# A four-layer streaming encoder: the next pre-norm per token tile, gating matmuls one chunk later, and another order in the attention units

## The chip, the cores and the metric

One Trainium2 chip, all 8 cores. Each core takes one of the 8 new streams (2048 frames) and two of the 16 running streams (2 × 16 frames); the weights are the same for all, and the cores exchange nothing. The metric is the device time of the slowest core, in microseconds.

## The reference

Four layers on rows of width 1024. A layer is `x += post_norm(mixer(pre_norm(x)))`, then `x += post_norm(swiglu(pre_norm(x)))`, with RMSNorm over the 1024 channels (eps 1e-6) and an FFN of width 2816.

```python
def rms_norm(x, g):
    xf = x.astype(jnp.float32)
    y = xf * lax.rsqrt(jnp.mean(xf * xf, axis=-1, keepdims=True) + EPS)
    return (y * g.astype(jnp.float32)).astype(x.dtype)
```

- Even mixer: one projection to 2560 columns. Head group A is gMLP gating over chunks of 128 positions: `u * (tril(W_s) LN(v) + b)` with a 128 × 128 matrix for each of four groups. Group B is a gated causal convolution of width 3. Both go through one output projection.
- Odd mixer: one projection to 2048 columns. Group C is trailing pooling over windows 2, 4, 8 and 16 with a linear map for each group. Group D is attention of each 64-frame chunk to itself and the 8 chunks before it, 8 heads of width 64, with a clipped relative bias. Running streams attend to 512 cached rows and their own 16.

Beside the two outputs, histories, caches and the normalised v rows are returned.

## The kernel before

**Layout.** Activations are kept with channels on the partitions: X (128 × 8 blocks × 1056 tokens, float32) and HY (the same shape, bf16). A stream is done in two passes of 1024 tokens. A pass has token tiles of 512; pass 1 has a third tile of 32 tokens, the running streams. All larger intermediates are slices of one buffer AR of 44 pages.

**Order and waits.** Nothing is scheduled: helpers (`mm`, `tr`, `act`, `tt`, `stt`, ...) append operations to one list, and each engine runs its own in the order in which they were emitted. An operation names keys that it reads and writes; it waits for the last writer of each, and a writer also for its readers. A key of AR is a whole page, `("AR", p)`. Matmuls do not wait for earlier matmuls. Since helpers make all operations, most rows of a profile stand on L235 (`mm`), L238 (`tr`), L241 (`act`), L244 (`tt`) or L253 (`stt`), and are told apart by their names. Weights come by 512 KB DMAs on POOL's queue, constants and outputs on SP's.

**PSUM.** Eight banks: 0 to 3 for projections ("mm"), 4 and 5 "aux", 6 and 7 in turn for the sums of squares ("st"). Attention uses them as it likes: three banks of scores for each of two units, ps6 and ps7 for outputs.

**Norms.** `pre_norm` (L429) takes the tiles in turn: 8 Squares of X on ScalarE into four SQ buffers, 8 matmuls with a ones matrix that add them up over channels and spread the sum over all partitions (`ps<-SQ,onesb`), Ln and Exp on ScalarE for the reciprocal root, and 8 operations on VectorE that write HY. `dense_out_residual` (L441) is the output projection of mixer (KC = 8) and FFN (KC = 22) with post-norm and residual. For each tile, 8 blocks of KC matmuls; after each, a Square and a scaled copy to FB on ScalarE; the ones-matmul of a block is held back by one block. Then Ln and Exp, and on VectorE 8 pairs: FB times the root, X plus FB. The sequence at a boundary is so: output matmuls of all tiles, then `pre_norm` of all tiles, then the next phase, from L985 and L995.

**Gating** (L576 to L597). For each chunk of 128 positions: 16 projection matmuls (`ps<-WST,HY`), bn_stats, Ln, Exp, normalise into LT, gain into VNt, then 12 matmuls, of which 4 are `ps<-WsT,AR` and 8 add the bias (BSH, BSL), and a copy. VNt has two buffers, both in one page:

```python
            VNt = [pg(23)[:, i * 512:(i + 1) * 512] for i in range(2)]
            kVN = kpg(23)
```

**Attention** (L724 to L814). A unit is 64 queries (16 in a running stream) and 4 heads: 16 chunks × 2 units for each of 2 odd layers and 2 passes, so 128 long units, and 8 short ones. `emit_S` computes scores of four full key blocks and one half block, with bias matmuls (TH, and THB in every second chunk); `emit_E` three exponentials on ScalarE; `emit_PV` 20 matmuls, reciprocal and product on VectorE into YD2; `emit_T` two transposes of YD2, and a copy on ScalarE to HY. Unit k uses buffer k % 2. YD2's two buffers are in page 35, and those of the half block's probabilities (PTZe, PTZo) in page 12. `run_units` emits for step k: S(k), E(k), PV(k-1), T(k-2).

## Time and profile before

| | us |
|---|---|
| median of 2 runs | 4579.75 (4579.33 to 4580.17) |
| the profiled execution | 4583.51 |
| its span on the slowest core | 4581.8 (others from 4565.1) |
| granted TensorE clock, mean of a core | 0.821 to 0.824 of 2.4 GHz |

The span is the time from the first to the last instruction of one core; all shares are of the span. The granted clock is at one of two levels at a time, 0.50 (1.2 GHz) or 1.00 (2.4 GHz), and means lie between. "Idle before" is time in which an engine did nothing just ahead of an instruction, with what it waited for behind the arrow; on an engine that is not the bottleneck it costs nothing. Starts of matmuls that follow each other without a wait lie closer together than their durations, since they overlap.

### The profile page before, as it was taken

The page shows a single profiled execution, that of the slowest core. Times are in us where ns is not written, and L with a number is a line of the kernel's source. Part 1 is how long each engine was busy: PE and PEld are TensorE (multiplying, and loading weights), DVE is VectorE, ACT ScalarE, POOL GpSimd, SP SyncE. Part 2 cuts the span into 40 slices and gives each one's busy share as a digit, 9 for nine tenths or more (in the row PEclk, how much of TensorE's full clock was granted, in tenths as well). Part 3 has the DMA queues.
Part 4 walks back from the last instruction along what each step waited for, and adds up shares of the span by engine and source line. Part 5 has one row for each costly group of instructions (what it writes and reads, how often), then busy time and mean ns, then how long its engine had stood idle before and what let it go on. Part 6 is the DMA issues. An engine that isn't in the chain of part 4 may idle for free.

```text
span 4581.8 us, 63453 instructions; the slowest of 8 cores (4565.1 to 4581.8 us)
## 1 busy us (share of the span) xinstructions
PE 3560.9 (78%) x23346; PEld 1854.2 (40%) x23346; DVE 1306.4 (29%) x2532; ACT 1309.2 (29%) x2686; POOL 305.2 (7%) x374
## 2 busy tenths in 40 slices
PE   4599785898599775996669967559966898763898
PEld 2234354343334354343334435424433344452344
DVE  1441312313331402312432140232142412213322
ACT  2031243412031243313122234242220413432413
POOL 0001000010011000110001000001000010000010
PEclk9699875999699865997779977569976898755998
DMA  5247121372156211463225422115421371302260
GB/s 95 27 55 108 29 36 20 44 99 37 19 72 90 38 25 19 62 82 96 28 29 76 68 46 37 19 41 85 59 37 19 47 106 31 61 1 57 37 89 39
DMA packets 324620, 236.46 MB, mean 52 GB/s; under 512 B 24306, under 2 KB 281906, under 8 KB 324320
## 3 DMA queue, kind: packets, MB, share of 16 engines
q0 software_dynamic: 291616, 193.22, 31.0%
q1 hardware_dynamic: 32704, 39.19, 2.8%
q8 instruction: 194, 3.18, 0.3%
q14 instruction: 106, 0.87, 0.1%
HBM read 410.13 MB, written 15.45 MB: 93 GB/s over the span
## 4 chain that ended last, share of the span: by engine, by line
PE 70%; DVE 14%; issue 6%; ACT 5%; DMA 4%; DVEq 0%; ACTq 0%; SPq 0%
PE ps L235 68%; DVE AR L244 3%; ACT AR L241 2%; DVE FB L244 2%; DVE X L244 2%; DVE AR L253 2%; PE ps L238 2%; DVE HY L253 1%; ACT ps L241 1%; DMA FB<-xp 1%; DMA y_p<-FB 1%; DVE AR L250 1%; ACT FB L241 1%; DMA FB<-rb_ext 1%; DVE BN L579 1%
## 5 line engine op out<-in xcount | busy, mean ns | idle before, releaser
L235 PE MATMUL ps<-HY,WST 128*128 128x512 bf16 (+1 forms) x9280 | 1714.1, 344 | 103.3 <-DVE AR L244 56.2
L235 PE MATMUL ps<-AR 128*128 128x512 bf16 (+5 forms) x9600 | 1163.4, 282 | 122.2 <-ACT AR L241 93.6
L235 PEld LDWEIGHTS ps<-HY,WST 128*128 128x128 bf16 x9280 | 790.4, 99 | 1022.9 <-issue 180.0
L235 PEld LDWEIGHTS ps<-AR 128*128 128x128 bf16 (+2 forms) x9600 | 692.8, 121 | 552.2 <-issue 141.0
L244 DVE TENSOR_TENSOR AR<-ps,SG 128x512 bf16<-128x512 f32 (+1 forms) x440 | 256.4, 591 | 992.1 <-PE ps L235 991.3
L241 ACT ACTIVATE SG<-ps 128x512 f32<-128x512 f32 (+1 forms) x440 | 228.0, 518 | 1023.8 <-PE ps L235 1001.1
L241 ACT ACTIVATE AR<-ps 128x512 bf16<-128x512 f32 (+7 forms) x716 | 355.3, 511 | 500.3 <-PE ps L235 346.2
L244 DVE TENSOR_TENSOR FB<-FB,ps 128x512 f32<-128x512 f32 (+1 forms) x320 | 186.2, 582 | 768.5 <-ACT ps L241 636.6
L235 PE MATMUL ps<-SQ,onesb 128*128 128x512 bf16 (+1 forms) x640 | 245.8, 418 | 194.0 <-ACT SQ L241 127.7
L241 ACT ACTIVATE SQ<-ps 128x512 bf16<-128x512 f32 (+1 forms) x320 | 165.3, 516 | 646.4 <-PE ps L235 646.3
L789 DVE RECIPROCAL REC<-ps 64x4 f32<-64x4 f32 (+1 forms) x136 | 23.7, 174 | 725.7 <-PE ps L235 725.7
L241 ACT ACTIVATE FB<-ps,GC 128x512 f32<-128x512 f32 (+1 forms) x320 | 193.6, 605 | 77.1 <-DVE X L244 77.1
L253 DVE SCALAR_TENSOR_TENSOR HY<-X,GC,ps 128x512 bf16<-128x512 f32 (+1 forms) x320 | 180.9, 643 | 115.8 <-ACT ps L241 114.8
L235 PEld LDWEIGHTS ps<-SQ,onesb 128*128 128x128 bf16 x640 | 65.4, 102 | 342.2 <-issue 313.2
L61 POOL DMA_DIRECT2D WST<-wg x88 | 79.3, 901 | 1847.4 <-PE ps L235 1847.4
L244 DVE TENSOR_TENSOR X<-X,FB 128x512 f32<-128x512 f32 (+1 forms) x320 | 189.6, 592 | 34.9 <-DVE FB L244 2.0
L235 PE MATMUL ps<-WST,HY 128*128 128x256 bf16 (+1 forms) x1152 | 186.5, 337 | 0.0
L238 PE MATMUL ps<-ident,FB 128*128 128x128 f32 (+4 forms) x210 | 48.9, 381 | 160.0 <-ACT FB L241 41.3
L241 ACT ACTIVATE SQ<-X 128x512 bf16<-128x512 f32 (+1 forms) x320 | 148.3, 541 | 24.0 <-PE ps L235 20.4
L235 PEld LDWEIGHTS ps<-WST,HY 128*128 128x128 bf16 (+1 forms) x1152 | 132.2, 118 | 46.0 <-issue 6.3
L238 PE MATMUL ps<-identb,AR 64*128 64x64 bf16 (+2 forms) x336 | 42.6, 235 | 138.1 <-DVE AR L244 118.3
L235 PE MATMUL ps<-WsT,AR 128*128 128x128 bf16 (+1 forms) x144 | 36.9, 263 | 134.7 <-DVE AR L244 118.0
(106 smaller groups left out, 1705.2 us busy)
## 6 DMA issues: line engine op xcount, KB each, us to landing
WST<-wg POOLq DMA_DIRECT2D x88, 512.0 KB, 7.6
WST<-wu POOLq DMA_DIRECT2D x88, 512.0 KB, 8.5
AR<-wd POOLq DMA_DIRECT2D x88, 512.0 KB, 10.3
WST<-evin POOLq DMA_DIRECT2D x40, 512.0 KB, 6.7
WST<-odin POOLq DMA_DIRECT2D x32, 512.0 KB, 7.7
AR<-evout POOLq DMA_DIRECT2D x16, 512.0 KB, 10.8
FB<-xp SPq DMA_DIRECT2D x16, 512.0 KB, 3.9
AR<-odout POOLq DMA_DIRECT2D x16, 512.0 KB, 9.9
```

The costliest lines, as they stand in the source:

```text
L61: return self.add(q, lambda e: e.dma_start(out=out, in_=in_, **kw), reads, writes, dma=True)
L235: P.add("pe", lambda e: e.matmul(out, lhsT=lhsT, rhs=rhs, start=start, stop=stop), r, w)
L238: P.add("pe", lambda e: e.transpose(out=out, in_=in_, identity=ident_), r, w)
L241: P.add("act", lambda e: e.activation(out=out, in_=in_, func=func, **kw), r, w)
L244: P.add(eng, lambda e: e.tensor_tensor(out=out, in0=in0, in1=in1, op=op), r, w)
L250: P.add(eng, lambda e: e.tensor_scalar(out=out, in0=in0, scalar1=s1, scalar2=s2, op0=op0, op1=op1), r, w)
L253: P.add("dve", lambda e: e.scalar_tensor_tensor(out=out, in0=in0, scalar=scalar, in1=in1, op0=op0, op1=op1), r, w)
L579: P.add("dve", lambda e_, b_=b_, m=m, i2=i2: e_.bn_stats(out=BN6[i2][0:m, :], in_=b_[0:m, :]), [kb], [("BN6", i2)])
L789: P.add("dve", lambda e_, ov=ov, rec=rec, nq=nq: e_.reciprocal(out=rec[0:nq, 0:4], in_=ov[:, :, 64]), [kob], [krec])
```

## The change

Three edits, and what they need. First, `dense_out_residual` gets a hook `after_tile`, and with it the next phase's pre-norm of a tile is emitted right after that tile's residual, ahead of the next tile's output matmuls. Second, the 12 gating matmuls and the copy of a chunk are emitted after the next chunk's projection and normalisation. Third, T(k-2) is emitted between S(k) and E(k), and is a matmul with the identity on all 128 rows that writes float32, in place of a transpose of 64 rows; page 35 is set to zero for that once more for each running stream.

```diff
         def pre_norm(ntype, l, tiles):
             for (t0, n) in tiles:
+                pre_norm_tile(ntype, l, t0, n)
+
+        def pre_norm_tile(ntype, l, t0, n):
+            if True:
                 sbank, skey = psget("st")
...
-        def dense_out_residual(Wv, wkeys, KC, src_fn, src_keys_fn, ntype, l, tiles):
+        def dense_out_residual(Wv, wkeys, KC, src_fn, src_keys_fn, ntype, l, tiles, after_tile=None):
...
                     tt(X[:, nb, t0:t0 + n], X[:, nb, t0:t0 + n], FB[:, nb, 0:n], ALU.add, [("FB", nb), ("X", nb, t0)], [("X", nb, t0)])
+                if after_tile is not None:
+                    after_tile(t0, n)
...
-                sbk, skb = psget("aux")
-                for g in range(4):
...
+                def gate(t0=t0, m=m, i2=i2):
+                    sbk, skb = psget("aux")
+                    for g in range(4):
+                        mm(sbk[:, g * 128:g * 128 + m], VNt[i2][0:m, g * 128:(g + 1) * 128], WST_T[e][0:m, g, 0:m], True, False,
+                           kVN + [("WsT", e)], [skb])
...
+                    act(SSB[:, :, t0:t0 + m], sbk[:].rearrange("p (g i) -> p g i", g=4)[:, :, 0:m], AF.Copy, [skb], kSSB)
+                if gate_pend[0] is not None:
+                    gate_pend[0]()
+                gate_pend[0] = gate
+            gate_pend[0]()
...
-            YD2 = [pg(35)[0:64, i * 256:(i + 1) * 256] for i in range(2)]
+            YD2 = [pg(35)[:, i * 256:(i + 1) * 256] for i in range(2)]
...
-                obv = ob[:].bitcast(BF16)
                 for hpl in range(2):
-                    tr(obv[:, 768 + hpl * 64:768 + hpl * 64 + nq], YD2[k % 2][0:nq, hpl * 128:(hpl + 1) * 128], identb[0:nq, 0:nq],
+                    mm(ob[:, 384 + hpl * 64:384 + hpl * 64 + nq], YD2[k % 2][:, hpl * 128:(hpl + 1) * 128], identb[:, 0:nq], True, True,
                        kpg(35) + ["identb"], [kob])
-                U["out"](u, obv[:, 768:896].rearrange("p (a q) -> p a q", a=2)[:, :, 0:nq], kob)
+                U["out"](u, ob[:, 384:512].rearrange("p (a q) -> p a q", a=2)[:, :, 0:nq], kob)
...
                     if k < n:
                         emit_S(k)
+                    if 2 <= k <= n + 1:
+                        emit_T(k - 2)
+                    if k < n:
                         emit_E(k)
                     if 1 <= k <= n:
                         emit_PV(k - 1)
-                    if 2 <= k <= n + 1:
-                        emit_T(k - 2)
...
                 for s in (range(2) if cfg["odd_sattn"] else []):
+                    mset(pg(35), 0.0, kPTZs)
...
+                    nxt = (lambda t0, n, l=l: pre_norm_tile(2, l, t0, n)) if cfg["ffn"] else None
...
+                    nxt = None
+                    if li + 1 < len(llist) and cfg["mixer"]:
+                        nxt = (lambda t0, n, l2=llist[li + 1]: pre_norm_tile(0, l2, t0, n))
                     dense_out_residual(WD_v, kpg(WD_PG, 22), KFF, lambda k, t0, n: A_v[:, k, t0:t0 + n],
-                                       lambda k, t0: [("AR", k)], 3, l, tiles)
+                                       lambda k, t0: [("AR", k)], 3, l, tiles, after_tile=nxt)
```

What stands in a row on TensorE at the end of layer 0's mixer in pass 0, before (ps6 collects tile 0's post-norm sum, `ps<-AR` are output matmuls):

```order
L235 MATMUL ps6<-SQ2,onesb 128x512 [waits s_act]
L235 MATMUL ps6<-SQ3,onesb 128x512 [waits s_act]
L235 MATMUL ps0<-AR 128x512 x8
L235 MATMUL ps1<-AR 128x512 x8
L235 MATMUL ps7<-SQ0,onesb 128x512 [waits s_act]
L235 MATMUL ps2<-AR 128x512 x8
L235 MATMUL ps7<-SQ1,onesb 128x512 [waits s_act]
```

After (ps7 now collects the next pre-norm's sum of tile 0):

```order
L235 MATMUL ps6<-SQ3,onesb 128x512 [waits s_act]
L235 MATMUL ps7<-SQ0,onesb 128x512 [waits s_act]
L235 MATMUL ps7<-SQ1,onesb 128x512 [waits s_act]
L235 MATMUL ps7<-SQ2,onesb 128x512 [waits s_act]
L235 MATMUL ps7<-SQ3,onesb 128x512 [waits s_act]
L235 MATMUL ps7<-SQ0,onesb 128x512 [waits s_act]
L235 MATMUL ps7<-SQ1,onesb 128x512 [waits s_act]
L235 MATMUL ps7<-SQ2,onesb 128x512 [waits s_act]
L235 MATMUL ps7<-SQ3,onesb 128x512 [waits s_act]
L235 MATMUL ps0<-AR 128x512 x8
L235 MATMUL ps1<-AR 128x512 x8
L235 MATMUL ps6<-SQ0,onesb 128x512 [waits s_dve,s_act]
```

The eight sums of the pre-norm of tile 0 moved from behind all of tile 1's blocks to ahead of the first.

TensorE at the first two gating chunks, before (WST2 and WST3 hold the projection's weights, WsT0 is the mask matrix):

```order
L235 MATMUL ps0<-WST2,HY 128x256 [waits s_dve,d_pool12]
L235 MATMUL ps0<-WST2,HY 128x256 x7
L235 MATMUL ps0<-WST3,HY 128x256 [waits d_pool13]
L235 MATMUL ps0<-WST3,HY 128x256 x7
L235 MATMUL ps4<-WsT0,AR 128x128 [waits s_dve]
L235 MATMUL ps4<-BSH,onesb 128x128
```

After:

```order
L235 MATMUL ps0<-WST2,HY 128x256 [waits s_dve,d_pool12]
L235 MATMUL ps0<-WST2,HY 128x256 x7
L235 MATMUL ps0<-WST3,HY 128x256 [waits d_pool13]
L235 MATMUL ps0<-WST3,HY 128x256 x7
L235 MATMUL ps1<-WST2,HY 128x256 [waits s_dve]
L235 MATMUL ps1<-WST2,HY 128x256 x7
L235 MATMUL ps1<-WST3,HY 128x256 x8
L235 MATMUL ps4<-WsT0,AR 128x128 [waits s_dve]
L235 MATMUL ps4<-BSH,onesb 128x128
```

Chunk 1's projection (ps1) now stands between chunk 0's (ps0) and its gating matmuls (ps4).

TensorE in attention, from the end of the scores of unit 2 to the scores of unit 3, before (`identb` rows are the output transposes, `64x65` rows are PV):

```order
L235 MATMUL ps2<-AR 128x64 x4
L235 MATMUL ps7<-AR 64x65 x4
L235 MATMUL ps7<-AR 64x65 [waits s_act]
L235 MATMUL ps7<-AR 64x65 x15
L238 MATMUL ps6<-identb,AR 128x64 [waits s_dve]
L238 MATMUL ps6<-identb,AR 128x64
L235 MATMUL ps3<-AR 128x64 x4
```

After:

```order
L235 MATMUL ps2<-AR 128x64 x4
L235 MATMUL ps6<-identb,AR 128x64 [waits s_dve]
L235 MATMUL ps6<-identb,AR 128x64
L235 MATMUL ps7<-AR 64x65 x4
L235 MATMUL ps7<-AR 64x65 [waits s_act]
L235 MATMUL ps7<-AR 64x65 x15
L235 MATMUL ps3<-AR 128x64 x4
```

And ScalarE's queue there, before (`AR<-ps` are exponentials, `HY<-ps6` is the output copy):

```order
L241 ACTIVATE AR<-ps0 128x512 [waits s_pe]
L241 ACTIVATE AR<-ps1 128x512 [waits s_act,s_pe]
L241 ACTIVATE AR<-ps2 64x256 [waits s_pe]
L241 ACTIVATE HY<-ps6 128x2x64 [waits s_pe]
L241 ACTIVATE AR<-ps3 128x512 [waits s_pe]
L241 ACTIVATE AR<-ps4 128x512 [waits s_pe,s_act]
```

After:

```order
L241 ACTIVATE HY<-ps6 128x2x64 [waits s_pe]
L241 ACTIVATE AR<-ps0 128x512
L241 ACTIVATE AR<-ps1 128x512 [waits s_act]
L241 ACTIVATE AR<-ps2 64x256
L241 ACTIVATE HY<-ps7 128x2x64 [waits s_pe]
```

The two output matmuls moved ahead of PV on TensorE, and the copy of unit 0 ahead of the exponentials of unit 2 on ScalarE.

## Rows read from the trace of the kernel before

**Rows 1.** The page: busy us of each engine
```profile
PE 3560.9 (78%) x23346; PEld 1854.2 (40%) x23346; DVE 1306.4 (29%) x2532; ACT 1309.2 (29%) x2686; POOL 305.2 (7%) x374
```

**Rows 2.** Timeline, pass 0, layer 0, mixer to FFN (start, us, instruction)
```profile
260.97 0.38 PE L235 MATMUL ps<-SQ,onesb 128*128 128x512 bf16 x1 [0.62 <-ACT SQ L241]
...
262.88 0.69 DVE L244 TENSOR_TENSOR FB<-FB,ps 128x512 f32<-128x512 f32 x1 [17.52 <-ACT ps L241]
...
273.44 0.69 DVE L244 TENSOR_TENSOR X<-X,FB 128x512 f32<-128x512 f32 x1
...
277.35 0.38 PE L235 MATMUL ps<-SQ,onesb 128*128 128x512 bf16 x1 [0.68 <-ACT SQ L241]
...
293.60 1.80 PE L235 MATMUL ps<-HY,WST 128*128 128x512 bf16 x6
...
296.27 150.59 PE L235 MATMUL ps<-HY,WST 128*128 128x512 bf16 x697 [0.28 <-DVE HY L253]
```

**Rows 3.** The page, costliest groups: busy, mean ns, idle before
```profile
L235 PE MATMUL ps<-SQ,onesb 128*128 128x512 bf16 (+1 forms) x640 | 245.8, 418 | 194.0 <-ACT SQ L241 127.7
...
L241 ACT ACTIVATE SQ<-X 128x512 bf16<-128x512 f32 (+1 forms) x320 | 148.3, 541 | 24.0 <-PE ps L235 20.4
...
L238 PE MATMUL ps<-identb,AR 64*128 64x64 bf16 (+2 forms) x336 | 42.6, 235 | 138.1 <-DVE AR L244 118.3
L235 PE MATMUL ps<-WsT,AR 128*128 128x128 bf16 (+1 forms) x144 | 36.9, 263 | 134.7 <-DVE AR L244 118.0
```

**Rows 4.** Timeline of TensorE: the wait of a gating chunk
```profile
170.31 0.27 PE L235 MATMUL ps<-WsT,AR 128*128 128x128 bf16 x1 [3.64 <-DVE AR L244]
```

**Rows 5.** Timeline: two attention units without THB, then one with THB
```profile
646.98 0.26 PE L238 MATMUL ps<-identb,AR 64*128 64x64 bf16 x2 [0.95 <-DVE AR L244]
...
651.89 0.26 PE L238 MATMUL ps<-identb,AR 64*128 64x64 bf16 x2 [0.95 <-DVE AR L244]
...
696.40 1.55 ACT L241 ACTIVATE AR<-ps 128x512 bf16<-128x512 f32 x3 [0.37 <-PE ps L235]
...
697.19 0.43 PE L235 MATMUL ps<-AR 128*64 128x65 bf16 x4
...
698.09 1.06 PE L235 MATMUL ps<-AR 128*64 128x65 bf16 x16 [0.47 <-ACT AR L241]
...
700.10 0.26 PE L238 MATMUL ps<-identb,AR 64*128 64x64 bf16 x2 [0.95 <-DVE AR L244]
```

**Rows 6.** Window of attention: length, busy of each engine, then PEclk
```profile
640.00:660.00 20.00, 13.30 (x203) 11.74 (x204) 2.37 (x8) 7.30 (x17) 0.00 (x0) 0.50 0.00 1
```

**Rows 7.** Window after an 18 us wait: busy of each engine, then PEclk
```profile
148.00:150.00 2.00, 2.00 (x6) 0.71 (x5) 0.22 (x1) 0.00 (x0) 0.00 (x0) 0.50 0.00 0
```

**Rows 8.** Timeline of TensorE after the same wait
```profile
146.10 9.44 PE L235 MATMUL ps<-HY,WST 128*128 128x512 bf16 x32 [18.31 <-DVE AR L244]
```

**Rows 9.** Timeline, pass 0, FFN to the odd layer 1
```profile
527.54 0.38 PE L235 MATMUL ps<-SQ,onesb 128*128 128x512 bf16 x1 [0.68 <-ACT SQ L241]
...
542.58 8.64 DVE L253 SCALAR_TENSOR_TENSOR HY<-X,GC,ps 128x512 bf16<-128x512 f32 x13
...
573.02 2.29 PE L235 MATMUL ps<-HY,WST 128*128 128x512 bf16 x5 [19.54 <-ACT AR L241]
```

**Rows 10.** Timeline, pass 1, layer 0, mixer to FFN
```profile
2391.16 0.38 PE L235 MATMUL ps<-SQ,onesb 128*128 128x512 bf16 x1 [0.62 <-ACT SQ L241]
...
2405.58 0.19 DVE L244 TENSOR_TENSOR FB<-FB,ps 128x32 f32<-128x32 f32 x1 [0.91 <-ACT ps L241]
...
2408.63 0.19 DVE L244 TENSOR_TENSOR X<-X,FB 128x32 f32<-128x32 f32 x1
...
2418.26 6.62 DVE L253 SCALAR_TENSOR_TENSOR HY<-X,GC,ps 128x512 bf16<-128x512 f32 x16 [0.99 <-ACT ps L241]
...
2419.97 16.64 PE L235 MATMUL ps<-HY,WST 128*128 128x512 bf16 x88
```

**Rows 11.** Timeline: TensorE in a unit at the upper clock
```profile
4019.45 0.29 PE L235 MATMUL ps<-AR 128*128 128x64 bf16 x4
```

More of the change, by code:

```diff
@@ L575, in even_mixer @@
                 chunks += [(1024, 16, 0), (1040, 16, 1)]
+            gate_pend = [None]
             for ci, (t0, m, sidx) in enumerate(chunks):
@@ L590, in even_mixer @@
                     OUT_KEYS.append(("o_av_s", e, sidx))
-                sbk, skb = psget("aux")
-                for g in range(4):
-                    mm(sbk[:, g * 128:g * 128 + m], VNt[i2][0:m, g * 128:(g + 1) * 128], WST_T[e][0:m, g, 0:m], True, False,
-                       kVN + [("WsT", e)], [skb])
-                    mm(sbk[:, g * 128:g * 128 + m], onesb[0:1, :], BSH[0:1, g * 128:g * 128 + m], False, False, ["onesb", "BSH"], [skb])
-                    mm(sbk[:, g * 128:g * 128 + m], onesb[0:1, :], BSL[0:1, g * 128:g * 128 + m], False, True, ["onesb", "BSL"], [skb])
-                act(SSB[:, :, t0:t0 + m], sbk[:].rearrange("p (g i) -> p g i", g=4)[:, :, 0:m], AF.Copy, [skb], kSSB)
+                def gate(t0=t0, m=m, i2=i2):
[3 more added lines that the diff above has]
+                           kVN + [("WsT", e)], [skb])
+                        mm(sbk[:, g * 128:g * 128 + m], onesb[0:1, :], BSH[0:1, g * 128:g * 128 + m], False, False, ["onesb", "BSH"], [skb])
+                        mm(sbk[:, g * 128:g * 128 + m], onesb[0:1, :], BSL[0:1, g * 128:g * 128 + m], False, True, ["onesb", "BSL"], [skb])
+                    act(SSB[:, :, t0:t0 + m], sbk[:].rearrange("p (g i) -> p g i", g=4)[:, :, 0:m], AF.Copy, [skb], kSSB)
[3 more added lines that the diff above has]
+            gate_pend[0]()
             for s in range(2):
@@ L982, in build_program @@
                 act(X[:, :, 1024:1056], b_[:, 0:256].rearrange("p (c t) -> p c t", c=8), AF.Copy, [kb], [("X", c, 1024) for c in range(8)])
-            for l in (cfg["layer_list"] if cfg["layer_list"] is not None else range(NL)):
+            llist = list(cfg["layer_list"] if cfg["layer_list"] is not None else range(NL))
+            normed = False
+            for li, l in enumerate(llist):
                 if cfg["mixer"]:
-                    pre_norm(0, l, tiles)
+                    if not normed:
+                        pre_norm(0, l, tiles)
+                    normed = False
+                    nxt = (lambda t0, n, l=l: pre_norm_tile(2, l, t0, n)) if cfg["ffn"] else None
                     if l % 2 == 0:
@@ L992, in build_program @@
                         dense_out_residual(WO_v, kpg(WO_PG, 8), 8, lambda k, t0, n: HY[:, k, t0:t0 + n],
-                                           lambda k, t0: [("HY", k, t0)], 1, l, tiles)
+                                           lambda k, t0: [("HY", k, t0)], 1, l, tiles, after_tile=nxt)
+                    normed = nxt is not None
                 if cfg["ffn"]:
-                    pre_norm(2, l, tiles)
+                    if not normed:
+                        pre_norm(2, l, tiles)
+                    normed = False
                     wd_th = resident_thunks(wd[l], KFF, WD_PG)
```

3 lines of the change are left out of this document (2 added, 1 removed).

## The prediction

> **What bounds the kernel now.** I read the busy line first: TensorE computes for 78% of the span, the other engines for under 30% [rows 1]. So only idle time of TensorE, and its clock, can be won or lost. Then I listed all idle stretches of TensorE over 1.3 us, by time, because the change touches three kinds of place:
> - The sandwich-norm boundaries, 14 of them (8 mixer to FFN, 6 FFN to the next mixer; 7 in each pass). In pass 0 the closing ones-matmul of tile 1 starts at 277.35 and the first FFN matmul at 293.60, with 16 sums of squares between; the first FFN block is then paced by VectorE's HY rows until 296.27 [rows 2]. After tile 0, by contrast, nothing is lost: tile 1's matmuls follow the sum at 260.97 at once, and tile 0's post-norm runs beside them.
> - The 36 gating chunks. Their WsT matmuls have 134.7 us idle ahead of them [rows 3], 3.64 us in a chunk [rows 4].
> - The attention units, 128 of 64 queries and 8 of 16. The transposes have 138.1 us idle ahead of them [rows 3], 0.95 us in a unit [rows 5], and the whole stretch runs at a granted clock of 0.50, the 1.2 GHz level [rows 6].
>
> **Part 1: pre-norm per tile.** The eight sums of squares of tile 0 now stand on TensorE ahead of tile 1's output matmuls, and TensorE takes its matmuls in order. The sums need tile 0's updated X. So the work that hid tile 0's post-norm is queued behind it. From rows 2: the closing sum starts at 260.97, VectorE's first FB product at 262.88, and its last X addition at 273.44 for 0.69 us, which ends 13.16 us after the closing sum. One Square and one ones-matmul follow, 0.54 and 0.42 us on average [rows 3] and some 0.2 us of hand-overs. So the next matmul starts some 14.3 us after the closing sum, 0.2 us of which were there before: 14.1 us of new stall. It is not free to restart either. After the 18.31 us wait at 146.10 the granted clock was 0.50 [rows 7] and 32 matmuls took 9.44 us [rows 8], against 32 × 0.216 = 6.9 at the pace of rows 2 (697 matmuls in 150.59 us). I take 2.4 us for a restart; the bounds are 0 (the sums keep the clock up) and twice that.
>
> In pass 0, mixer to FFN and FFN to an even mixer (5 boundaries): before, the tile 1 side cost 296.27 - 277.35 = 18.9 us less the 7 matmuls done by then (1.5 us), so 17.4. After, it costs 14.3 (the same chain; HY of tile 0 is long ready, which is the part that the change wins) and 2.4 for the restart. Net 14.1 + 2.4 + 14.3 + 2.4 - 17.4 = +15.8, × 5 = +79.
>
> In pass 0, FFN to an odd mixer (2): TensorE soon runs dry and waits until 573.02 for a chain of constants and memsets on VectorE that begins when the last HY row ends, at 551.2, 23.7 us after the sum at 527.54 [rows 9]. After: X is done at 13.2, Square and sum by 13.9, Ln and Exp put the first HY row 1.9 later as at 262.88, and 8 rows of 0.66 (13 took 8.64) end at 21.1. So 2.6 us are won here and 16.5 lost on tile 0: +13.9, × 2 = +28.
>
> Pass 1 has a third tile of 32 tokens. Before, the closing sum of tile 1 at 2391.16 to the first FFN matmul at 2419.97 took 28.8 us, tile 2's matmuls included [rows 10], and a restart of 2.4 follows. After, tile 0 costs 16.5; tile 1 costs 14.3; then comes tile 2, whose X update stands on VectorE behind HY of tile 1: 1.5 us to the first HY row, 5.3 for its eight rows, the small X update 3.2 (in rows 10 from 2405.58 to 2408.82), Square and sum 0.5, so 10.6; and the restart 2.4. Net 16.5 + 14.3 + 10.6 + 2.4 - 28.8 - 2.4 = +12.6, × 5 = +63. At the 2 boundaries to an odd mixer the last HY row ended 33.7 us after the closing sum (2418.26 + 6.62 - 2391.16). After it would be 14.3 + 10.1 + 2.6 (sum, Ln, Exp and eight small rows) = 27.0: won 6.7, lost 16.5, +9.8, × 2 = +20.
>
> Part 1 in all: 79 + 28 + 63 + 20 = +190 us. No DMA moves: the pre-norm issues none, and the order on the POOL and SP queues stays.
>
> **Part 2: gating matmuls deferred.** The gate of chunk i is emitted after chunk i+1's projection and its normalisation. But both VNt buffers are halves of one page with one key, so the gate of chunk i reads "the page", last written by the normalisation of chunk i+1. It waits for that, behind chunk i+1's 16 matmuls: the wait of 3.64 us stands where it stood, after each projection [rows 4]. Only the first chunk's wait of each call goes, for the last gate has nothing new to wait for: 4 calls × 3.7 = -15. Bounds: 0, and -30 if a second wait shrinks. The full 134.7 us would need the two halves to be separate keys.
>
> **Part 3: attention order.** The output transpose of unit k-2 waited for VectorE's product of unit k-1, since YD2 is one page as well. Emitted before PV(k-1), it now reads what was written a unit ago, and that 0.95 us goes. What is late next is ScalarE. Its queue was exp(k), copy of k-2; now the copy comes first, and it needs the output matmul, which stands behind all scores of unit k. Exp(k) so starts after S(k) instead of beside it, and PV(k-1) still waits for exp(k), since the partial-block tile PTZ is one page too. By rows 5, unit with THB: output matmuls at 697.19 (where the first four of PV stood), done 697.45, copy 0.28 from 697.55, exps 1.55 from 697.8 to 699.35, the other 16 PV matmuls from 699.5, next unit at 700.36 (16 take 1.06, and the next starts 0.19 before their end); before, it followed the transposes of 700.10 at 700.29. For the other kind (4.91 us apart, 646.98 to 651.89) the same working gives 4.8. Average -0.03 us × 128 = -4 us. I keep -26 and +26 (0.2 us per unit either way, the size of one hand-over). That the transpose becomes a matmul on 128 rows costs nothing that a row shows, for both stream the same columns; the 8 sample units and their one extra memset per sequence lie inside this bound.
>
> The Trainium skill (TensorE: Matmul & The Clock Gate, Part 4) says a transpose-mode matmul does not count as activity for the clock gate. By that rule the new form could lift the clock in attention; the trace neither shows nor excludes it, since 0.50 stands there for units in which transposes are 2 of some 48 matmuls. What it would make of the time is the first rival below.
>
> **The sum.** +190 - 15 - 4 = +171 us on the profiled execution's 4583.5, which is 3.8 over the median of 4579.75. Forecast 4751 us, 3.7% slower. A measurement of this kernel can tell about 2% from no change, that is 92 us.
>
> **Rivals.**
> 1. Attention turns to the 2.4 GHz level; this one ends not slower by 2%. Place: the 128 long units. Now work and wait form one stretch each per unit, not two. Price: about 44 matmuls of a unit lie in its chain (scores, output, 16 of PV); four take 0.29 us at the upper level [rows 11] against 0.43 [rows 5], of which the fixed last part takes a share, so I take 0.022 us each: 0.97 us; some 0.15 comes back as a wait for VectorE. 0.8 × 128 = -102 gives 4649. It decides from 0.62 us per unit (80 us, to 4671). For it: rows 11 show a short visit to that level. Against: it fell back in the same unit, and the share of time in which TensorE works does not change. 8%.
> 2. The change does what its words say at parts 2 and 3: the shared pages do not bind, all 36 and 128 waits go and exp is not late: -119 - 118 in place of -19 gives about 4533. Against: the keys in the code. 2%.
> 3. Tile 0's stall is short, because the X update and squares proceed by column block and TensorE gets tile 1 going early: boundaries then win their 2 us each, 4580 - 28 - 19 = about 4533. Against: the order on TensorE, where tile 1's first matmul stands behind the eighth sum. 3%.
> 4. The stall is there but the clock holds (8 sums in it): without 14 restarts of 2.4 us, 4717. This is inside my forecast's range.
>
> **How the numbers follow.** Forecast with its bounds 87%, rival 1 8%, rivals 2 and 3 5%. Low end: no restarts (-34), attention at its low bound (-22), rounding of pass 1 (-10): 4685. High end: restarts double (+34) and attention at +20 of its bound: 4805. Part of the forecast's own weight lies outside this, and rivals 1 to 3 all do, in sum under 2 in 10. Slower by over 2%: 0.87; within 2%: 0.09; faster by over 2%: 0.04.
>
> **What would show it.** Right: at every boundary a second idle stretch of about 14 us on TensorE, after tile 0 (and in pass 1 after tile 1 too), broken only by eight ones-matmuls 1.39 us apart; the idle ahead of the ones-matmuls by SQ grows by over 150 us; WsT's idle falls only to about 120; the output matmul's idle in attention is near 0 and PV's grows to about 2 us in a unit, with a unit still 4.7 to 4.9 us; attention's granted clock stays 0.50. Wrong: tile 1's matmuls starting within 2 us of tile 0's closing sum, a WsT idle under 40, or a clock over 0.7 in attention.

## The result, and the profile after

The changed kernel takes 4.1% longer: the ratio of its runs to those of the kernel before is 1.0413, 95% interval 1.0398 to 1.0429. Executions of either kernel that took several per cent longer, at a lower granted clock on the cores of one die or both, are not counted. The profiled execution of the changed kernel took 4773.8 us where that of before took 4583.5, so 190 us are to be found (171 were forecast: 4751 us, within the range of 4685 to 4805).

TensorE computes 17 us longer than in [rows 1] and is busy for 75% of the span instead of 78%: the time came as waiting. The page's busy line:

```profile
PE 3577.9 (75%) x23346; PEld 1849.2 (39%) x23346; DVE 1311.7 (27%) x2536; ACT 1318.7 (28%) x2686; POOL 305.2 (6%) x374
```

The boundary of [rows 2] in the changed kernel (timeline of TensorE and VectorE, pass 0, layer 0, mixer to FFN; start, us, instruction):

```profile
254.19 0.38 PE L235 MATMUL ps<-SQ,onesb 128*128 128x512 bf16 x1 [0.62 <-ACT SQ L241]
...
256.10 0.69 DVE L244 TENSOR_TENSOR FB<-FB,ps 128x512 f32<-128x512 f32 x1 [17.52 <-ACT ps L241]
...
258.45 0.59 PE L235 MATMUL ps<-SQ,onesb 128*128 128x512 bf16 x1 [3.89 <-ACT SQ L241]
259.85 0.58 PE L235 MATMUL ps<-SQ,onesb 128*128 128x512 bf16 x1 [0.81 <-ACT SQ L241]
...
268.21 0.59 PE L235 MATMUL ps<-SQ,onesb 128*128 128x512 bf16 x1 [0.75 <-ACT SQ L241]
268.59 6.09 PE L235 MATMUL ps<-AR 128*128 128x512 bf16 x16
...
287.17 0.38 PE L235 MATMUL ps<-SQ,onesb 128*128 128x512 bf16 x1 [0.62 <-ACT SQ L241]
```

After tile 0's closing sum at 254.19 TensorE gets only eight ones-matmuls, one per VectorE addition, and tile 1's first output matmul starts at 268.59, 14.4 us later. The first 16 of them then take 6.09 us, where 16 at the pace of [rows 2], 0.216 us each, take 3.5. From closing sum to closing sum it is 33.0 us; in [rows 2] it was 16.4.

The groups of instructions that answer to [rows 3] (busy, mean ns | idle before and what ended it):

```profile
L235 PE MATMUL ps<-SQ,onesb 128*128 128x512 bf16 (+1 forms) x640 | 267.0, 420 | 353.0 <-ACT SQ L241 334.6 <-DVE FB L244 9.9 <-DVE X L244 7.3
...
L241 ACT ACTIVATE SQ<-X 128x512 bf16<-128x512 f32 (+1 forms) x320 | 172.1, 548 | 218.2 <-DVE X L244 178.8 <-PE ps L235 22.4 <-DVE FB L244 16.4
...
L235 PE MATMUL ps<-identb,AR 128*128 128x64 bf16 (+1 forms) x272 | 38.6, 234 | 16.0 <-DVE AR L244 11.6 <-DVE AR L256 3.8
L235 PE MATMUL ps<-WsT,AR 128*128 128x128 bf16 (+1 forms) x144 | 37.3, 268 | 126.7 <-DVE AR L244 110.1 <-DVE AR L256 16.6
```

The idle time ahead of the ones-matmuls grew by 159 us, that of the WsT matmuls fell by only 8, and the output matmul of attention hardly waits any more. Where that last wait went shows in the groups by shape, PV (128x65) in the kernel before, then in the changed one:

```profile
L235 PE MATMUL ps<-AR 128*64 128x65 bf16 x2560 | 187.9, 243 | 94.0 <-ACT AR L241 92.0 <-ACT HY L241 2.1
```

```profile
L235 PE MATMUL ps<-AR 128*64 128x65 bf16 x2560 | 185.4, 242 | 208.1 <-ACT AR L241 208.1
```

114 us more ahead of PV, against 102 fewer ahead of the output matmuls and K transposes together (138.1 in [rows 3]; now 16.0, and 19.7 for the 64 transposes, which are a group of their own): one wait took the place of the other. A gating wait (answer to [rows 4]) and an attention unit (answer to [rows 5]), timeline of TensorE of the changed kernel:

```profile
161.26 0.27 PE L235 MATMUL ps<-WsT,AR 128*128 128x128 bf16 x1 [5.25 <-DVE AR L244]
...
170.63 0.27 PE L235 MATMUL ps<-WsT,AR 128*128 128x128 bf16 x1 [3.64 <-DVE AR L244]
...
682.07 0.43 PE L235 MATMUL ps<-AR 128*64 128x65 bf16 x4
684.09 1.39 PE L235 MATMUL ps<-AR 128*64 128x65 bf16 x20 [1.60 <-ACT AR L241]
...
688.83 1.39 PE L235 MATMUL ps<-AR 128*64 128x65 bf16 x20 [1.60 <-ACT AR L241]
```

A unit is 4.74 us (684.09 to 688.83), with one wait of 1.60 or 1.74 us in it. The first call of attention (32 long units) by windows (length, busy of PE, PEld, DVE, ACT, POOL, then PEclk, the granted clock). Each window reaches some 15 to 30 us past the last long unit, which ends at 774 before and at 795 after. Before:

```profile
626.00:803.00 177.00, 99.36 (x1484) 85.54 (x1484) 40.90 (x108) 58.32 (x130) 3.17 (x4) 0.51 0.09 13
```

and after, with the third call:

```profile
650.00:812.00 162.00, 93.38 (x1480) 84.85 (x1480) 31.83 (x94) 52.63 (x126) 3.17 (x4) 0.51 0.10 14
...
2929.00:3099.00 170.00, 91.95 (x1486) 81.87 (x1484) 39.85 (x100) 55.26 (x131) 3.18 (x4) 0.54 0.09 14
```

So the granted clock stays at the 1.2 GHz level but for short visits to the upper one. Of the long units alone the same holds: before, TensorE is busy for 96.51 of 148 us (626 to 774) at a clock of 0.51, after, for 92.45 of 145 us (650 to 795) at 0.51. From unit to unit that is 4.79 and 4.69 us in the first call.

Laid side by side by the closing sums of all boundaries, the two traces give this account (us; the forecast's own terms beside it):

| where | forecast | measured |
|---|---|---|
| tile 0, stall and restart, 14 boundaries | +231 | +236.6 |
| later tile, pass 0, 4 mixer to FFN and 1 FFN to even | -4 | -6.5 |
| later tile, pass 0, 2 FFN to odd | -5 | -1.9 |
| later tiles, pass 1, 4 mixer to FFN and 1 FFN to even | -19 | -16.8 |
| later tiles, pass 1, 2 FFN to odd | -13 | +10.3 |
| gating, 4 calls | -15 | -12.7 |
| attention, 4 calls | -4 | -15.4 |
| ahead of the first boundary | 0 | -3.0 |
| sum | +171 | +190.6 |

The two spans differ by 190.2 us (4581.8 and 4772.0); the sum is off by the rounding of its rows. The row ahead of the first boundary is no effect of the change: the start of the first gating call lies between 152.4 and 155.7 us in the traces of all the kernels here.

Two smaller things come out of this. At FFN to mixer tile 0 costs 17.6 us on average (105.8 over 6), at mixer to FFN 16.4 (130.8 over 8). ScalarE comes from Silu there and loads a table before Ln. Before, that stood beside tile 1's matmuls; now it is on the path. Changed kernel, ScalarE and TensorE (the closing sum is at 495.21):

```profile
495.67 1.28 ACT L241 ACT_TABLE_LOAD   x1
...
500.75 0.59 PE L235 MATMUL ps<-SQ,onesb 128*128 128x512 bf16 x1 [5.17 <-ACT SQ L241]
```

The first sum waits 5.17 us, and 3.89 where no table is loaded: 1.28 more, the length of the load. The other is the row that went the wrong way, pass 1 to an odd mixer. Before (VectorE's first step of the bias tables, and TensorE at the first transposed K):

```profile
2704.88 0.68 DVE L244 TENSOR_TENSOR FB<-FB,CFAR 128x512 f32<-128x512 f32 x1
...
2727.36 0.66 PE L238 MATMUL ps<-ident,FB 128*128 128x128 f32 x2 [18.26 <-ACT FB L241]
```

and after:

```profile
2819.86 1.36 DVE L253 SCALAR_TENSOR_TENSOR HY<-X,GC,ps 128x32 bf16<-128x32 f32 x8 [1.44 <-ACT ps L241]
2832.22 0.69 DVE L244 TENSOR_TENSOR FB<-FB,CFAR 128x512 f32<-128x512 f32 x1 [11.01 <-DMA FB<-rb_ext]
...
2856.19 0.66 PE L238 MATMUL ps<-ident,FB 128*128 128x128 f32 x2 [27.97 <-ACT FB L241]
```

Counted from the closing sum of tile 1, VectorE has its last HY row done earlier, as forecast (27.5 us after it, at 2821.22, where it was 33.7), and then stands 11.01 us on the first rb_ext load; at the other such boundary 8.89. That load goes into FB 6 and 7 and so has to wait for the last X update. Before, sums and HY rows of three tiles followed that update and hid the load; VectorE found its data ready at 2704.88.

### The profile page after: what moved, and what is told of

It is laid out like the page before. It is cut to its first block, busy times and chain, and to the rows that moved or that the text cites. A ratio compares the mean times of both kernels' runs of the same rounds, so it can differ in the third digit from the quotient of the medians.

```text
span 4772.0 us, 62894 instructions; the slowest of 8 cores (4751.0 to 4772.0 us)
## 1 busy us (share of the span) xinstructions
PE 3577.9 (75%) x23346; PEld 1849.2 (39%) x23346; DVE 1311.7 (27%) x2536; ACT 1318.7 (28%) x2686; POOL 305.2 (6%) x374
## 4 chain that ended last, share of the span: by engine, by line
PE 67%; DVE 15%; ACT 8%; DMA 5%; issue 4%; DVEq 0%; ACTq 0%; SPq 0%
PE ps L235 67%; ACT AR L241 4%; DVE X L244 4%; DVE FB L244 3%; DVE AR L244 2%; DVE AR L253 2%; DMA FB<-rb_ext 1%; ACT ps L241 1%; DVE HY L253 1%; ACT SQ L241 1%; PE ps L238 1%; ACT HY L241 1%; ACT FB L241 1%; DMA FB<-xp 1%; DVE AR L250 1%
## 5 line engine op out<-in xcount | busy, mean ns | idle before, releaser
L235 PE MATMUL ps<-SQ,onesb 128*128 128x512 bf16 (+1 forms) x640 | 267.0, 420 | 353.0 <-ACT SQ L241 334.6
L241 ACT ACTIVATE SQ<-X 128x512 bf16<-128x512 f32 (+1 forms) x320 | 172.1, 548 | 218.2 <-DVE X L244 178.8
L241 ACT ACTIVATE HY<-ps 128x128 bf16<-128x128 f32 (+1 forms) x136 | 37.1, 273 | 381.0 <-PE ps L235 381.0
L235 PE MATMUL ps<-HY,AR 128*128 128x512 bf16 (+1 forms) x640 | 139.7, 369 | 0.6 <-issue 0.6
## 6 DMA issues: line engine op xcount, KB each, us to landing
AR<-wd POOLq DMA_DIRECT2D x88, 512.0 KB, 11.6
```

What stands on the lines that cost most here:

```text
L235: P.add("pe", lambda e: e.matmul(out, lhsT=lhsT, rhs=rhs, start=start, stop=stop), r, w)
L241: P.add("act", lambda e: e.activation(out=out, in_=in_, func=func, **kw), r, w)
```

## The experiments

Each is compared with the kernel before on the same chip. The first three are the change's three parts, each alone on the kernel before; of their diffs only the line that matters is repeated.

**Part 1 alone.**

```diff
+                if after_tile is not None:
+                    after_tile(t0, n)
```

> The kernel before with part 1 alone (pre-norm per tile at all 14 boundaries); gating and attention as before. My theory: the 14 stalls after tile 0 are nearly all of the slowdown, and the FFN to odd-mixer boundaries of pass 1 carry 24 us more than I had forecast. Read from the two traces, part 1 comes to about +222 us, so this kernel should take 4.8% longer than before, about 4800 us (4785 to 4815), more than the full change does. Rival: parts 2 and 3 carry some of the loss themselves, by a clock that their denser work lowers or by exp starting later; then this kernel is at or under the full change, below 4770 us.

Measured: 1.0491 (1.0476 to 1.0505), 4802 us, +225. The group of the ones-matmuls reads as in the full change:

```profile
L235 PE MATMUL ps<-SQ,onesb 128*128 128x512 bf16 (+1 forms) x640 | 267.0, 420 | 352.0 <-ACT SQ L241 333.3 <-DVE FB L244 12.9 <-DVE X L244 4.4
```

Part 1 carries all of the loss, and more than the change as a whole, as expected; the rival falls.

**Part 2 alone.**

```diff
+                if gate_pend[0] is not None:
+                    gate_pend[0]()
+                gate_pend[0] = gate
```

> The kernel before with part 2 alone: gating matmuls one chunk late, both VNt halves still on one key. My theory: only the first wait of each of the four calls goes, so -13 us (-10 to -18), 0.3% faster, and the idle time ahead of the WsT matmuls falls by only 8 to 15 us from 134.7. Rival: the deferral does hide the waits and it was the stalls of part 1 that took the gain back; then -80 to -120 us, and WsT's idle under 40.

Measured: 0.9971 (0.9960 to 0.9982), so -13 us, as expected; WsT's idle fell from 134.7 to 126.3 and not below 40, so the rival falls.

```profile
L235 PE MATMUL ps<-WsT,AR 128*128 128x128 bf16 (+1 forms) x144 | 37.2, 267 | 126.3 <-DVE AR L244 109.6 <-DVE AR L256 16.7
```

**Part 3 alone.**

```diff
+                    if 2 <= k <= n + 1:
+                        emit_T(k - 2)
                     if k < n:
                         emit_E(k)
```

> The kernel before with part 3 alone: attention order scores, output matmul, exps, PV, with the output as a matmul on 128 rows. My theory: exps start later and PV waits 1.6 to 1.8 us for them, so a unit is only 0.1 us shorter: -10 to -18 us, 0.3% faster. Rival: the order by itself saves the 0.95 us that the transposes waited and the full change gave it back elsewhere; then about -100 us, 2% faster.

Measured: 0.9966 (0.9952 to 0.9980), so -16 us, within the range expected. Part of it is the clock and not the order: the first of the four calls ran at 0.60 in this trace (0.51 before) and took 9 us less, the third at 0.55 and took 7 less, the other two 4 to 5. PV's idle, by shape, is that of the full change:

```profile
L235 PE MATMUL ps<-AR 128*64 128x65 bf16 x2560 | 182.1, 239 | 208.4 <-ACT AR L241 208.4
```

The three parts add up to 225 - 13 - 16 = 196 us, the full change to 189 (0.0413 of 4580). Each is known to some 7 us, and within that they do not act on each other.

**Bias tables in SG.** In the changed kernel:

```diff
-                tmp = SMALL[0:rows, 0:8 * cols].rearrange("p (h q) -> p h q", h=8)
-                tmp2 = SMALL[0:rows, 512:512 + 8 * cols].rearrange("p (h q) -> p h q", h=8)
+                tmp = SG[0][0:rows, 0:8 * cols].rearrange("p (h q) -> p h q", h=8)
+                tmp2 = SG[1][0:rows, 0:8 * cols].rearrange("p (h q) -> p h q", h=8)
```

with keys ("SG", 0) and ("SG", 1) in place of KSM. 

> The changed kernel, all three parts, with one difference: the odd mixer's bias tables are built in the two SG tiles instead of FB 6 and 7, so that the first load from rb_ext need not wait for the last X update. My theory of the two FFN to odd-mixer boundaries of pass 1, which came out 24 us longer than forecast: VectorE stands 11 us on that load after the last HY row, where before it had landed long since. Then the wait of 11 us goes at both, the chain of constants ends earlier by that much, and the kernel takes 15 to 30 us less than the change, about 4750 (ratio to before 1.035 to 1.038). Rival: the chain is held by something else that now ends late (the stashed K and V loads, or the memsets themselves); then it is within 5 us of the change, ratio 1.041.

Measured: 1.0399 (1.0384 to 1.0414), 4760 us: 6 us less than the change, whose ratio lies inside this interval, so here the trace decides and not the time. VectorE and TensorE at the same boundary of pass 1:

```profile
2818.04 0.68 DVE L244 TENSOR_TENSOR SG<-SG,CFAR 128x512 f32<-128x512 f32 x1
...
2828.76 0.69 DVE L244 TENSOR_TENSOR SG<-SG,CFAR 128x512 f32<-128x512 f32 x1 [8.17 <-DMA SG<-rb_ext]
...
2845.72 0.66 PE L238 MATMUL ps<-ident,FB 128*128 128x128 f32 x2 [20.65 <-ACT FB L241]
```

The wait of 11 us is gone, as expected, but VectorE now waits 8.17 us for the second load, where it had waited 3.57. Four resident weight loads of 512 KB (odout) run in this stretch, at 140 to 215 GB/s for 13 to 14 us in both kernels; the rb_ext load that falls among them is the slow one. TensorE's wait falls from 27.97 to 20.65, and from 26.21 to 17.27 at the other boundary. From tile 1's closing sum to the first matmul behind the K and V projections the two boundaries take 7.7 and 7.2 us less, 15 in all, the low end of the 15 to 30 expected. So 15 of the 24 us went with the buffer. That the weight loads are the rest is read from the trace and was not tried by itself.

**A key for each VNt half, with part 2.**

```diff
-                    tt(VNt[i2][0:m, :], LT[i2][0:m, :], VGB[0:m, :], ALU.mult, kLT[i2] + ["VGB"], kVN)
+                    tt(VNt[i2][0:m, :], LT[i2][0:m, :], VGB[0:m, :], ALU.mult, kLT[i2] + ["VGB"] + kVN, [("VN", i2)])
```

and the gate reads kVN and ("VN", i2); the page key stays as something read, which guards it against its other users. 

> The kernel before with part 2 and one thing more: the two halves of page 23 (VNt) get a key each, so the gate of chunk i waits for its own normalisation only. My theory: the shared key is what kept the deferral from working. Then the idle time ahead of the WsT matmuls falls from 126 us (part 2 alone) to under 25, and the kernel takes 105 to 150 us less than before, ratio 0.967 to 0.977. Rival: with the wait gone, the projection of the next chunk runs into another one (a PSUM bank or LT), and less than half of it, under 60 us, is won: ratio over 0.987.

Measured: 0.9634 (0.9592 to 0.9675), so -168 us, a little beyond the range. The group of the gates, and a window of the chunks:

```profile
L235 PE MATMUL ps<-WsT,AR 128*128 128x128 bf16 (+1 forms) x144 | 30.9, 222 | 26.1 <-DVE AR L244 17.0 <-DVE AR L256 8.8
...
158.00:210.00 52.00, 48.61 (x297) 26.16 (x298) 22.10 (x37) 12.73 (x30) 4.93 (x6) 0.93 0.27 34
```

109 us of idle time are gone from the 134.7. The rest I had left out: without the gaps the granted clock is 0.93. This window goes on past the last chunk, at 185; from 153 to 185, the chunks alone, it is 0.95. In the kernel before it was 0.60 inside the chunks:

```profile
160.00:215.00 55.00, 33.67 (x168) 18.48 (x168) 13.68 (x24) 6.60 (x18) 0.00 (x0) 0.60 0.03 4
```

**Keys for YD2 and PTZ, attention in the order of before.**

```diff
-                act(ptz[lo:hi, :, 0:nq], b_[lo:hi, 0:256].rearrange("p (h q) -> p h q", h=4)[:, :, 0:nq], AF.Exp, [kb], kptz, scale=0.125)
+                act(ptz[lo:hi, :, 0:nq], b_[lo:hi, 0:256].rearrange("p (h q) -> p h q", h=4)[:, :, 0:nq], AF.Exp, [kb] + kptz, [("PTZ", k % 2)], scale=0.125)
...
-                   ALU.mult, [kob, krec], kpg(35))
+                   ALU.mult, [kob, krec] + kpg(35), [("YD2", k % 2)])
```

and the readers alike. 

> The kernel before in its own attention order (scores, exps, PV, output transpose in transpose mode), but with a key for each half of YD2 and for each parity of PTZ. My theory: the page keys make both waits of a unit (0.47 us ahead of PV's last 16 and 0.95 us ahead of the transposes by the trace of before). With them gone a unit takes 3.2 to 3.6 us at the 1.2 GHz level, 150 to 190 us less in all: ratio 0.958 to 0.968. Rival A: work without gaps lifts the stretch to the 2.4 GHz level, a unit takes 2.3 to 2.9 us and the kernel 240 to 320 us less, ratio 0.930 to 0.948, with a granted clock over 0.8 in attention. Rival B: exps of the unit are late in ScalarE's queue whatever the keys: under 60 us.

Measured: 0.9211 (0.9180 to 0.9241), so -361 us. Rival A holds, beyond its range. TensorE's PV rows, and a window of attention:

```profile
631.05 0.79 PE L235 MATMUL ps<-AR 128*64 128x65 bf16 x20 [0.17 <-ACT HY L241]
...
632.93 0.80 PE L235 MATMUL ps<-AR 128*64 128x65 bf16 x20
...
634.74 0.82 PE L235 MATMUL ps<-AR 128*64 128x65 bf16 x20
...
640.00:660.00 20.00, 19.39 (x522) 17.60 (x519) 6.09 (x22) 17.96 (x44) 0.00 (x0) 1.00 0.02 4
```

A unit takes 1.8 to 1.9 us (1.87 over the first call) in place of 4.8, at a granted clock of 1.00, the 2.4 GHz level. Of the 2.9 us won 1.42 are the two waits. TensorE's own work in a unit falls from 3.1 to 1.8 us by the windows (96.51 of 148 us before, 54.48 of 57 here), and that 1.3 is the clock; some 0.2 are smaller gaps. TensorE is now busy for 19.39 of 20 us, and ScalarE, with 17.96, is close behind it. The two keys were not tried one by one.

**The same, with the output as a matmul.** With the mset of page 35 and YD2 on 128 rows as in part 3, and

```diff
-                    tr(obv[:, 768 + hpl * 64:768 + hpl * 64 + nq], YD2[k % 2][0:nq, hpl * 128:(hpl + 1) * 128], identb[0:nq, 0:nq],
+                    mm(ob[:, 384 + hpl * 64:384 + hpl * 64 + nq], YD2[k % 2][:, hpl * 128:(hpl + 1) * 128], identb[:, 0:nq], True, True,
```

> As the previous one (split keys, order of before), but the output goes through a matmul on 128 rows in float32 in place of a transpose in transpose mode. What I weigh is the rule that a transpose does not count as activity for the clock: by it this kernel has the higher granted clock in attention and takes less time, by 20 us or more. My own theory: two of some 46 matmuls decide nothing, the two kernels are within 15 us and their granted clocks in attention within 0.03.

Measured: 0.9199 (0.9159 to 0.9238), and 1.00 in its attention too. The two kernels are 5 us apart: two of some 46 matmuls in one form or the other decide nothing here. This was the rule of the Trainium skill that the forecast weighed (TensorE: Matmul & The Clock Gate, Part 4: a transpose does not count as activity for the gate): the stretch reached the upper level with transposes in it and without them, so these runs neither bear the rule out nor speak against it.

**Part 1, tile 0's pre-norm inside tile 1.** In the loop over output blocks, tile 1, behind the matmuls of block 7 (mixer) or 4 (FFN):

```diff
+                    if ti == 1 and nb == at and held:
+                        after_tile(*held.pop(0))
                     if pend is not None:
                         pend()
```

> The kernel before with part 1 in another place: tile 0's pre-norm is emitted inside tile 1 (after the matmuls of its last output block at mixer to FFN, of its fifth at FFN to mixer), the others after the last tile, as before. My theory: what costs is only that the sums stand ahead of tile 1's matmuls on TensorE. Behind them there is no stall after tile 0, and HY of tile 0 is ready at the boundary: 3 to 7 us won at each of 14, 30 to 90 us less than before, ratio 0.980 to 0.994. Rival: the boundary ends when the last tile's chain of post-norm, squares and HY ends, whatever is ready of tile 0, and VectorE's eight HY rows of tile 0 now stand ahead of it: within 10 us of before, or up to 40 us more.

Here the ones-matmul of one output block of tile 1 sums the square of another block, since the SQ ring turns further before it reads; number and shapes of all instructions are those of the full computation. Measured: 4638 to 4647 us, some 1.4% more than before, the rival's side and past its 40 us. TensorE at the first boundary:

```profile
280.74 0.38 PE L235 MATMUL ps<-SQ,onesb 128*128 128x512 bf16 x1 [1.87 <-ACT SQ L241]
296.05 3.39 PE L235 MATMUL ps<-SQ,onesb 128*128 128x512 bf16 x8 [14.93 <-DVE FB L244]
299.28 5.99 PE L235 MATMUL ps<-HY,WST 128*128 128x512 bf16 x27
```

No stall stands after tile 0, and of part 1's 225 us all but some 62 are gone: it was the place of the sums on TensorE that cost them. But 18.5 us pass from the closing sum to the first FFN matmul, and 16.3 in [rows 2] (277.35 to 293.60): HY of tile 0 is ready and waits behind tile 1's sums in TensorE's queue, and VectorE's rows for it come ahead of tile 1's post-norm.

**Part 1, tile 1's sums behind tile 0's first blocks.** As above, with the square read in time, sums in the other PSUM pool, and

```diff
         def fm_block(stage, jj, t0, n):
+            flush(t0)
```

where flush emits the pre-norm of tile t0 if it is still owed. 

> The kernel before with part 1 in a third form. Tile 0's pre-norm stands inside tile 1 as in the last form; that of tiles 1 and 2 is emitted only ahead of the first matmul that reads it, so behind the first FFN or projection blocks of tile 0 (at the odd mixer all are emitted at its start). My theory: idle time at a boundary is the chain from the closing sum to the last tile's HY, less what TensorE has to do meanwhile that stands ahead of the sums in its queue. Now four blocks of tile 0 (some 7 us) stand there at mixer to FFN: about 4 us won at each of 8, little at the other 6, in all 15 to 60 us less than before, ratio 0.987 to 0.997. Rival: VectorE's eight HY rows of tile 0, ahead of tile 1's post-norm, lengthen that chain by the 5.3 us that is won: ratio over 0.998.

Measured: 1.0180 (1.0151 to 1.0210), +82 us. Both my number and the rival's are missed. The first boundary:

```profile
282.12 0.38 PE L235 MATMUL ps<-SQ,onesb 128*128 128x512 bf16 x1 [2.08 <-ACT SQ L241]
283.12 10.84 PE L235 MATMUL ps<-HY,WST 128*128 128x512 bf16 x31 [0.28 <-DVE HY L253]
293.80 2.77 PE L235 MATMUL ps<-SQ,onesb 128*128 128x512 bf16 x6
...
303.13 42.05 PE L235 MATMUL ps<-HY,WST 128*128 128x512 bf16 x174 [3.70 <-DVE HY L253]
```

FFN starts 1 us after the closing sum of tile 1, and yet tile 1's first FFN matmul comes 42.6 us after the closing sum of tile 0 (at 260.56); by [rows 2] it came 40.5 us after (260.97 to about 301.5, 24 matmuls of 0.216 behind 296.27). The 31 matmuls took 10.84 us, not 6.7: they are paced by HY rows and run at a mean clock of 0.69, and the table loads for Silu and back for Ln, 1.28 us each, now stand inside the chain. At FFN to the odd mixer the eight sums stand between the closing sums, 3.3 us, and from the second one to TensorE's restart it is 45.4 us as before. Apart from the ones-matmuls TensorE has the same matmuls in the same order in both kernels, so the two traces can be compared matmul by matmul. The profiled executions differ by 80 us. Of these 69 arise from the last output matmul to the 100th FFN matmul at the 8 mixer to FFN boundaries, 6.2 to 7.1 at each in pass 0 and 8.9 to 11.6 in pass 1. 20 arise inside tile 1's output at the 6 FFN to mixer boundaries, 3.4 at each, and 13 are won back right behind it. So the loss sits at every boundary to an FFN. At the first of them 2 us have arisen by tile 1's first FFN matmul and 4 more behind it, where 13 matmuls take 7.1 us in place of 2.8. How this splits between VectorE's rows, the table loads and the clock was not tried.

**The same, two FFN stages by tile.**

```diff
-                    for j in range(11):
+                    for js in [(0, 1)] + [(j,) for j in range(2, 11)]:
...
                         for (t0, n) in tiles:
+                            for (j, sg_, su_) in st2:
```

> As the previous one, and the first two weight stages of each FFN are worked through tile by tile, so that eight blocks of tile 0 (some 14 us) stand ahead of tile 1's sums. By my theory another 4 to 7 us are covered at each of the 8 mixer to FFN boundaries: 30 to 55 us less than the previous form. Rival: all four WST buffers are then held until tile 1 is through, the third stage's load (7.5 to 9.7 us) comes late and takes it back: within 10 us of the previous form, with an idle of several us ahead of the third stage.

Measured: 1.0265 (1.0236 to 1.0295): 39 us more than the previous form, not less.

```profile
297.87 5.34 PE L235 MATMUL ps<-HY,WST 128*128 128x512 bf16 x24 [2.82 <-DVE AR L244]
303.05 3.80 PE L235 MATMUL ps<-SQ,onesb 128*128 128x512 bf16 x8
310.56 19.66 PE L235 MATMUL ps<-HY,WST 128*128 128x512 bf16 x72 [3.71 <-DVE HY L253]
333.66 11.56 PE L235 MATMUL ps<-HY,WST 128*128 128x512 bf16 x45 [3.45 <-DMA WST<-wu]
```

The rival's wait for the third stage is there, 3.45 us; besides, products by SG stand behind tile 1's post-norm on VectorE and hold TensorE for 2.82. Compared with the previous form in the same way, 3 to 9 us arise behind the 100th matmul in seven of the eight FFNs, 43 in all, and 4 are won elsewhere; that fits the wait for the third stage's weights.

**The changed kernel with split keys.** All three parts, and the keys of the two kernels above. 

> The changed kernel, all three parts as they are, with one thing more: a key for each half of VNt, of YD2 and for each parity of PTZ. My theory: parts 2 and 3 are worth little in the change because of the keys and not because of their order; part 1's cost of 222 us is apart from them. By the runs with split keys (-167 us for the gates, -361 for attention in the order of before) this kernel takes 4580 + 222 - 167 - 361, about 4275 us, ratio 0.925 to 0.943. Rival: the new attention order is itself worse once the waits are gone, since the output copy stands ahead of the exps on ScalarE and waits for TensorE, and ScalarE is 90% busy there; then a unit takes 0.5 us or more longer, over 60 us in all: ratio over 0.947.

Measured: 4276.5 and 4277.4 us, against 4577.3 us before on the same chip: 0.934, given without an interval since it rests on two executions. The expectation's sum of the single results was 4275. Attention (PV starts on TensorE):

```profile
621.41 1.02 PE L235 MATMUL ps<-AR 128*64 128x65 bf16 x24
623.30 1.13 PE L235 MATMUL ps<-AR 128*64 128x65 bf16 x24
```

A unit takes 1.9 us (1.98 over the first call, where the order of before took 1.87, some 14 us over 128 units). So the order of part 3 does little harm, far from the rival's 0.5 us; it was the keys that left it nothing to win.

**What the runs point to.** The kernel before with part 2, both sets of keys, and the bias tables built in SG ahead of the FFN output that precedes an odd mixer:

```diff
+                    if l % 2 == 0:
+                        build_odd_consts(l // 2)
                     dense_out_residual(WD_v, kpg(WD_PG, 22), KFF, lambda k, t0, n: A_v[:, k, t0:t0 + n],
```

and the QTZ memsets behind the K projections. 

> The kernel before with what the runs point to: gating deferred and a key for each VNt half, attention in the order of before with a key for each YD2 half and PTZ parity, no part 1; and the odd mixer's bias tables built in the two SG tiles ahead of the preceding FFN output instead of at the mixer's start, the two QTZ memsets moved behind the K projections. My theory: the gains add up (-167, -361), and the chain of constants, 18.8 us on VectorE from 551.14 to 569.9 in the trace of before, leaves all 4 boundaries to an odd mixer: another -60 to -75. Together 3970 to 4010 us, ratio 0.867 to 0.876. Rival: with the constants gone something else ends last there (the stashed K and V loads in pass 1, the other memsets), and only the first two gains remain: ratio 0.882 to 0.890.

Measured: 0.8686 (0.8652 to 0.8720), 602 us less than before by the ratio; the median is 3968 us. Its busy line, and TensorE at the place of [rows 9]:

```profile
PE 3323.4 (84%) x23346; PEld 1692.7 (43%) x23346; DVE 1306.8 (33%) x2532; ACT 1292.3 (33%) x2686; POOL 305.2 (8%) x374
...
512.70 7.07 PE L235 MATMUL ps<-HY,WST 128*128 128x512 bf16 x32 [0.78 <-ACT AR L241]
```

The wait of 19.54 us at 573.02 is 0.78 here. Constants and memsets leave four such places. From tile 1's closing sum to the first matmul behind the K and V projections these take 20.9, 21.2, 17.8 and 18.4 us less in the trace, 78 in all, a little more than the 60 to 75 expected. By the ratios it is 602 - 168 - 361 = 73. What the tables and what the memsets give by themselves was not tried.

## Why the prediction was right, and where it was not

- **Part 1, the stall after tile 0: right.** 14.3 us forecast, 14.4 in the trace; restart 2.4 forecast, 6.09 - 3.5 = 2.6 found, so the clock did not hold through the stall (rival 4). Part 1 alone costs 225 us, and with tile 0's sums moved back into tile 1 it cost 62 in one form and 82 in another, so the cause is shown and not only argued. The three forms without that stall still came out slower than before: to take it away is not yet a gain. The chain post-norm, squares, HY of the last tile sets the end, and by their traces the pre-norm of tile 0 gets in its way on VectorE, on ScalarE (tables) and on TensorE (eight sums ahead of the closing one).
- **Part 1, pass 1 to an odd mixer: the term that failed.** "Won 6.7" at each; lost 5.2 on average, 24 us in all. The step let the odd mixer's chain start when the last HY row ends. In [rows 9] it does, because sums and HY rows of all tiles after the last X update had covered the first rb_ext load. I counted what the change moved on VectorE and not what that had been hiding. "No DMA moves" was true of the order only. With the bias tables in SG that wait was gone, a part of it came back on the next load, and 15 of the 24 us were won back. The other 9 are not shown by a run.
- **Part 1, FFN to mixer:** the table load when ScalarE comes from Silu, 1.28 us at six boundaries, is 8 us that the forecast missed, since it took the stall from a boundary without one.
- **Part 2: right in size (-15, measured -13) and in cause.** With its own key for each half the same deferral is worth -168. The forecast's bound for that, 134.7, was too low: it had only the idle time, not the clock.
- **Part 3: right in cause, 11 us too small.** The wait moved from the output to PV, 1.60 to 1.74 us in a unit where about 2 were expected. The first call's units, at a clock of 0.51 in both kernels, became 0.10 us shorter where 0.03 had been worked out. In the third call it was 0.23, with short visits to the upper clock (0.55 over its units).
- **The number:** 171 forecast, 190 measured. It came this close in part because the misses have both signs, +24 and +8 in part 1 and -11 in attention.
- **Rival 1, the clock:** it did not come with the change, whose units keep a gap each. That it was there to be had was right: with next to no gap a unit is 1.87 us, where the rival had allowed for 4.0.
- **Rivals 2 and 3:** the keys bind, as part 2 alone and the split keys show, and tile 1's matmuls stand behind the eighth sum, in the trace.

## What to carry to other kernels

Work moved to an earlier place on an in-order engine takes with it the wait for its data: ask what stands behind it in that queue, and what the time that it leaves had been hiding (here a load that waited for the same buffer). Where double buffers share one dependency key, look at the keys before the order: here a deferral and a new order were worth 13 and 16 us with the shared keys, and keys alone were worth 361. And a wait in a stretch at the lower clock can be worth more than its length, once the last of its kind is gone; here it was twice that.

## What the runs showed of the hardware

- The same attention work ran at a granted clock of 0.51 with a gap or two in each unit (TensorE busy for 96.51 of 148 us) and at 1.00 without (19.39 of 20). One gap of 1.6 us left in place of two of 0.47 and 0.95 changed little (0.51 to 0.55 in the four calls); both gone, the unit fell from 4.8 to 1.87 us, by twice what the gaps were long.
- In the kernel before VectorE waited 3.0 to 4.4 us for each load of 128 or 256 KB from rb_ext that was not hidden. In the changed kernel with its bias tables in SG it waited 8.17 us for one of 256 KB that fell among four weight loads of 512 KB. In the changed kernel the first load of the same place, also among them, was there 13.8 us after the last X update that it had to await (2818.41 to 2832.22).
- After the stall of 14 us behind tile 0, in which TensorE ran only eight ones-matmuls, 16 output matmuls took 6.09 us, where 16 at the steady pace take 3.5; the granted clock in the first 3 us of them (268 to 271) was 0.50.
